# A hybrid encoder step on eight cores: weights in pieces of 512 columns with five staged, and decay matrices from rows of cumulative gates broadcast through memory

## The diff under test

- Where TensorE summed a full decay matrix, it now makes one product of 128 columns more in the gates' stage (`tiny`): cumulative gates as rows, one per head and tile. ScalarE copies them out (`ctr`), a DMA writes them to memory (`ctw`), another reads them back broadcast over all 128 partitions (`cbl`), GpSimd adds the mask (`cm`), and ScalarE takes four exponentials per tile, one a head, with the negative cumulative gate as bias. The stages `gu` and `dec` are gone.
- The weights of `w_in` are laid out in memory piece by piece: a piece still has 512 KB, but covers 2 x 128 rows of 512 columns, so that the columns are complete in eighths and no longer in quarters. Five pieces can be under way; two more staging buffers share their place with tiles of the recurrence.
- The slots of all stages are others, and blocks and tiles at the two ends have offsets of their own (`HEAD`, `TAIL`). Of the tables the diff shows those of the weights and tokens; those of the inverse and the recurrence also have new numbers.

```diff
-        "wc": (-61.1, -50.75, -44.75, -43.85, -43.4, -35.25, -35, -34.95, -27.45, -17.95, -17.2, -16.9, -16.6, -16.5, -16.2, -15.75, -15.65, -15.35, -12.65, -12.55, -12.05, -12.05, -12, -8.2, -3.1, 2.45, 4.7, 12.4, 13.35, 15.5, 22.8, 27.3, 32.2, 36, 38.25, 42.8, 49.8, 51.05, 51.75, 55.35)}
-FIRST = {"s0": (66.25, 0), "sbs": (66.75, 7), "s3x": (82.25, 4), "osx": (83.25, 0), "so": (75.5, 3)}
-
-PAIRS = {"q": [0, 2.25, 4.25, 11.25, 18.5, 20.75], "g": [5.75, 8.75], "z": [4.5, 12.75], "c": [24.5, 27.5],
-         "x": [26.75, 32.25], "b": [31.25, 44.75]}
+        "wc": [-97.15, -91.6, -81.65, -67.45, -32.25, -23.35, -16.6, -16.5, -13.7, -11.75, -2.75, 0.75, 1.1, 1.45, 2.9, 5.1, 6.3, 11.8, 12.4, 12.95, 13.15, 13.75, 14, 16.75, 18.05, 21.2, 24.85, 25.4, 26.75, 28.75, 29.85, 30.4, 35.45, 36.05, 39.35, 49.65, 57.55, 58.35, 59.05, 63]}
+FIRST = {"s0": (44.5, 6), "sbs": (65.25, 3), "s3x": (81.5, 5), "osx": (83.75, 0), "so": (84.75, 0)}
+
+HEAD = {"block": [-0.25, 0, 0], "token": [-8.25, -8.25, 0], "tile": [0, 0, 0, 0, 0]}
+TAIL = {"block": [0, -0.25], "token": [0, 0], "tile": [0, -0.25, -0.25, -0.25, 0]}
...
-WBLK = [2, 3, 1, 0]
-
-TOKENS = {"xsq": (-5.25, 1, 3), "hb": (13.25, 5.25, 6), "xt": (17.75, 2.5, 0), "hT": (19.25, 3, 3),
-          "gu": (30.75, 2, 6), "dec": (34, 1.25, 1), "dexp": (34, 6, 6), "xrs": (7.75, 16.25, 2),
-          "ab": (21.75, 15.75, 2), "abe": (24.25, 10, 5), "gexp": (28.75, 2.25, 4), "gg": (29, 9, 1),
-          "tiny": (28.75, 0, 8), "egx": (31.25, 4.25, 7)}
-SINGLE = ("xrs", "ab", "abe", "gexp", "gg", "tiny", "egx")
-
-AFTER = {"mm1": (0.25, 5), "ev": (2, 6), "hin": (1, 4), "hout": (5.25, 4), "tap": (2.25, 7), "conv0": (4, 5),
-         "conv1": (4.25, 1), "silu": (7, 0), "xtap": (0.5, 7), "xconv": (3.25, 1), "mixa": (8.25, 5),
-         "uh": (35.75, 5), "tq": (22, 5)}
+WBLK = [5, 6, 7, 3, 4, 1, 2, 0]
+NSTG = 5
+
+TOKENS = {"xsq": (-7.5, 0.5, 7), "hb": (13, 3.75, 8), "xt": (15.75, 3.25, 7), "hT": (16.25, 5.75, 2),
+          "cm": (35.25, 5.5, 3), "dexp": (43, 2, 5), "ctw": (28.25, 1, 1), "cbl": (33.5, 0.75, 6),
+          "xrs": (5, 20.25, 1), "ab": (25.25, 23.25, 5), "abe": (27.75, 18, 0), "gexp": (29.25, 8.25, 6),
+          "gg": (29.5, 1.25, 0), "tiny": (28.75, 2.5, 2), "egx": (30, 5.5, 3)}
+SINGLE = ("xrs", "ab", "abe", "gexp", "gg", "tiny", "egx", "ctw", "cbl")
...
-        if i + 3 < 40:
-            add(at, 9.1, "wl", i + 3)
+        if i + NSTG < 40:
+            add(at, 9.1, "wl", i + NSTG)
...
+    def edge(kind, i, n):
+        if i < len(HEAD[kind]):
+            return HEAD[kind][i]
+        return TAIL[kind][i - n] if i >= n - len(TAIL[kind]) else 0
+
     for b in range(nb):
-        p0 = 2 * SLOTS * (b - 1)
+        p0 = 2 * SLOTS * (b - 1) + edge("token", b, nb)
...
-        x0 = 2 * SLOTS * b
+        x0 = 2 * SLOTS * b + edge("block", b, nb)
...
-        a = SLOTS * t + START
+        a = SLOTS * t + START + edge("tile", t, 2 * nb - 1)
...
-    w_in = din("w_in", [D, DP])
+    w_in = din("w_in", [32, 128, 1024])
...
-        gU = [sb("gU%d" % i, [128, 4, 128]) for i in range(2)]
+        cb = sb("cb", [128, 2, 4, 128])
+        ctr = sb("ctr", [8, 128])
+        negc = [sb("negc%d" % i, [128, 8]) for i in range(2)]
+        rows = [nc.dram_tensor("rows%d" % i, [8, 128], F32).ap() for i in range(2)]
...
+        stA = sb("stA", [128, D])
+        stB = sb("stB", [128, D])
+        S32 = [sb("S320", [128, 4, 128]), stA[:, 0:512].rearrange("p (h i) -> p h i", h=4)]
+        ov = stA[:, 512:1024].rearrange("p (h i) -> p h i", h=4)
+        rr, zv, rv, mixG0 = [stB[:, k * 256:k * 256 + 256].bitcast(BF16).rearrange("p (h i) -> p h i", h=4)
+                             for k in range(4)]
+        mixG = [mixG0, sb("mixG1", [128, 4, 128], BF16)]
...
-                c0, k = WBLK[i // 8] * 1024, i % 8
-                return w_in[k * 128:(k + 1) * 128, c0:c0 + 1024], w_in_bf[:, k, c0:c0 + 1024], k
+                c0, k = WBLK[i // 4] * 512, 2 * (i % 4)
+                return w_in[i], w_in_bf[:, k:k + 2, c0:c0 + 512], k
             k = i - 32
             return w_out[k * 128:(k + 1) * 128, :], w_out_bf[:, k, :], None
 
         def wstage(i):
-            return [xres[:, 0, :], xres[:, 1, :], yt[:]][i % 3]
+            return [xres[:, 0, :], xres[:, 1, :], yt[:], stA[:], stB[:]][i % NSTG]
+
+        def wdone(i):
+
+            return 2 * i if i <= 32 else 32 + i
+
+        WALL = wdone(40)
...
+                elif st == "ctw":
+                    n = 4 * ntile(b)
+                    w.wait_ge(s["egx"], 3 * b + 3)
+                    w.wait_ge(s["d_cb"], 16 * max(b - 1, 0))
+                    e.dma_start(out=rows[b % 2][0:n, :], in_=ctr[0:n, :]).then_inc(s["d_ct"], 16)
+                elif st == "cbl":
+                    n = ntile(b)
+                    w.wait_ge(s["ident"], 4)
+                    w.wait_ge(s["d_ct"], 16 * b + 16)
+                    w.wait_ge(s["dexp"], 4 * first_tile(b))
+                    e.dma_start(out=cb[:, 0:n].rearrange("p j h i -> p (j h i)"),
+                                in_=rows[b % 2][0:4 * n, :].rearrange("r i -> (r i)").partition_broadcast(128)).then_inc(s["d_cb"], 16)
...
-                    w.wait_ge(s["wcv"], 8 * WBLK.index(c // 8) + 8)
+                    w.wait_ge(s["wcv"], 8 * WBLK.index(c // 4) + 8)
...
-                    e.matmul(out[:, 2 * n:24], lhsT=cs(C_ONE), rhs=gseg[:] if b == 0 else g, start=True,
-                             stop=True).then_inc(s["ring"], 1)
-                elif st == "dec":
-                    w.wait_ge(s["gu"], first_tile(b) + x + 1)
-                    out = bank(st, b, x)
-                    e.matmul(out[:], lhsT=cs(C_SSL if b == 0 else C_PSL), rhs=gU[x][:].rearrange("p h i -> p (h i)"),
-                             start=True, stop=False)
-                    e.matmul(heads(out), lhsT=ident[:], rhs=over_heads(mneg[0 if b == 0 else 1][:]), start=False,
+                    e.matmul(out[0:n, 32:160], lhsT=g, rhs=mi, start=True, stop=True)
+                    e.matmul(out[:, 2 * n:24], lhsT=cs(C_ONE, 1).to_broadcast([128, 128]), rhs=gseg[:] if b == 0 else g, start=True,
                              stop=True).then_inc(s["ring"], 1)
...
                 elif st == "egx":
+                    n = 4 * ntile(b)
                     w.wait_ge(s["ring"], taken("tiny", b, 0))
+                    w.wait_ge(s["d_ct"], 16 * b)
+                    e.copy(out=ctr[0:n, :], in_=bank("tiny", b, 0)[0:n, 32:160]).then_inc(s["egx"], 1)
+                    if b >= 2:
+                        w.wait_ge(s["dexp"], 4 * first_tile(b - 1))
+                    e.activation(out=negc[b % 2][:, 0:n], in_=bank("tiny", b, 0)[:, 0:n], func=AF.Copy, scale=-1.0).then_inc(s["egx"], 1)
                     if b >= 3:
                         w.wait_ge(s["ss32"], 16)
...
-                    w.wait_ge(s["ring"], taken("dec", b, x))
+                    w.wait_ge(s["cm"], n + 1)
+                    w.wait_ge(s["egx"], 3 * b + 3)
                     w.wait_ge(s["attn"], max(n - 2, 0))
                     w.wait_ge(s["gts"], max(n - 2, 0))
-                    e.activation(out=GTi[n % 3][:].rearrange("p h i -> p (h i)"), in_=bank("dec", b, x)[:],
-                                 func=AF.Exp).then_inc(s["dexp"], 1)
+                    for h in HS:
+                        e.activation(out=GTi[n % 3][:, h, :], in_=cb[:, x, h, :], func=AF.Exp,
+                                     bias=negc[b % 2][:, 4 * x + h:4 * x + h + 1]).then_inc(s["dexp"], 1)
...
-                    w.wait_ge(s["d_w%d" % (i % 3)], 16 * (i // 3 + 1))
+                    w.wait_ge(s["d_w%d" % (i % NSTG)], 16 * (i // NSTG + 1))
                     if k is None:
                         e.tensor_copy(out=dst, in_=wstage(i)).then_inc(s["wcv"], 1)
                     else:
-                        e.tensor_scalar(out=dst, in0=wstage(i), scalar1=lnpre_t[:, k:k + 1], scalar2=None,
-                                        op0=ALU.mult).then_inc(s["wcv"], 1)
+                        for j in range(2):
+                            e.tensor_scalar(out=dst[:, j, :], in0=half(wstage(i), j, 512), scalar1=lnpre_t[:, k + j:k + j + 1],
+                                            scalar2=None, op0=ALU.mult).then_inc(s["wcv"], 1)
...
-                elif st == "gu":
+                elif st == "cm":
+                    w.wait_ge(s["d_cb"], 16 * b + 16)
                     w.wait_ge(s["ident"], 4)
-                    w.wait_ge(s["g"], b + 1)
-                    if b > 1 or (b == 1 and x == 0):
-                        w.wait_ge(s["ring"], taken("dec", b - 1, x))
-                    e.tensor_tensor(out=gU[x][:], in0=over_heads(cs(C_SMI if b == 0 else C_PMI)),
-                                    in1=over_cols(gt[b % 2][:, x, :]), op=ALU.mult).then_inc(s["gu"], 1)
+                    e.tensor_tensor(out=cb[:, x], in0=cb[:, x], in1=over_heads(mneg[0 if b == 0 else 1][:]),
+                                    op=ALU.add).then_inc(s["cm"], 1)
...
```

(72 more changed lines are left out.)

9 lines of the change are left out of this document (2 added, 7 removed).

## What the kernel has to compute

```python
h = rmsnorm(x, ln_pre)
b_a, c_a, x_a, z_a, qkv, z_g, a_dec, b_beta = split(h @ w_in)      # 1024 -> 4104 columns
y_a = b_a * causal_conv3(c_a * x_a) * silu(z_a)
q, k, v = split(silu(causal_conv4(qkv)))                           # 4 heads of 128
q, k = l2norm(q), l2norm(k)
g = -exp(a_log) * softplus(a_dec + dt_bias); beta = sigmoid(b_beta)
# gated delta rule in blocks of c tokens, per head:
gb = cumsum(g)                                                     # inside a block
decay[i, j] = exp(gb[i] - gb[j]) if i >= j else 0
a_mat = strict_lower((k * beta) @ k.T * decay); t_mat = inverse(I + a_mat)
u, w = t_mat @ (v * beta), t_mat @ (k * beta * exp(gb))
attn = (q @ k.T) * decay; kdec = k * exp(gb[-1] - gb)
v_new = u - w @ S; o = (q * exp(gb)) @ S + attn @ v_new
S = S * exp(gb[-1]) + kdec.T @ v_new                               # block after block
y_g = rmsnorm(o, gdn_norm_w) * silu(z_g)
y = x + rmsnorm(concat(y_a, y_g) @ w_out, ln_post)
```

## Where the time went without the edit

| | before |
|---|---|
| median of 3 runs | 1914.0 us (1912.76 to 2102.46) |
| profiled execution: its time, and the span of its slowest core | 1915.69 us, 1914.1 us |
| busy: TensorE, VectorE, ScalarE, GpSimd | 91%, 82%, 66%, 47% |
| chain that ended last, by engine | PE 62%, DVE 12%, issue 12%, ACT 6%, DMA 4% |
| longest waits of TensorE | 46.7 us for `gseg` (VectorE), 41.3 us for `hb` (VectorE) |
| 8-column float32 product of the gates (L581), 2 records each | x64, 10.9 us |
| exponential of a decay matrix (L800), 128x512 | x65, 38.8 us, 597 ns each |
| DMA, issue to landing, 512 KB | `sb_xres<-w_in` 8.2 us, `yp<-sb_xres` 3.0 us |

### Its profile

How to read it: one execution, slowest core, us unless ns; L and a number is a source line. 1 busy time by engine, 2 the same in 40 slices (tenths; PEclk the granted TensorE clock), 3 DMA queues, 4 the chain that set the end, 5 groups by cost and what they waited for, 6 DMA issues and landing times.

```text
span 1914.1 us, 67013 instructions; the slowest of 8 cores (1885.3 to 1914.1 us)
## 1 busy us (share of the span) xinstructions
PE 1734.5 (91%) x22397; PEld 1342.6 (70%) x22397; DVE 1575.2 (82%) x3859; ACT 1258.7 (66%) x2749; POOL 908.3 (47%) x1485
## 2 busy tenths in 40 slices
PE   0179999999999999999999999999999999999973
PEld 0167777777777777777777777777777777777751
DVE  2377888888888888888888889888888888888872
ACT  0156667776677767776777777776677777777641
POOL 0033455445555455455554555445554555544541
PEclk9999999999999999999999999999999999999986
DMA  9961222212221222222222222222222222221113
GB/s 174 181 170 54 60 68 68 68 35 57 68 68 48 67 68 68 68 46 48 66 69 56 64 68 68 68 48 51 62 68 57 57 68 68 68 64 40 35 46 72
DMA packets 40816, 131.60 MB, mean 69 GB/s; under 512 B 4640, under 2 KB 10144, under 8 KB 40480
## 3 DMA queue, kind: packets, MB, share of 16 engines
q1 hardware_dynamic: 31120, 93.24, 16.9%
q0 software_dynamic: 9360, 34.08, 11.4%
HBM read 91.52 MB, written 35.79 MB: 67 GB/s over the span
## 4 chain that ended last, share of the span: by engine, by line
PE 62%; DVE 12%; issue 12%; ACT 6%; DMA 4%; POOL 1%; DVEq 1%; ACTq 0%; POOLq 0%; SPq 0%
PE ps_pP L559 29%; PE ps_pO L757 6%; PE ps_pT L757 6%; DVE sb_accq L959 4%; DMA sb_xres<-w_in 4%; PE ps_pP L588 3%; ACT sb_accq L819 3%; PE ps_pL L646 3%; PE ps_pP L550 2%; PE ps_pT L661 2%; PE ps_pL L651 1%; ACT sb_pre L809 1%; DVE sb_acc L983 1%; DVE sb_S L1063 1%; PE ps_pS L699 1%
## 5 line engine op out<-in xcount | busy, mean ns | idle before, releaser
L559 PE MATMUL ps_pP<-sb_hT,sb_w_in_bf 128*128 128x256 bf16 (+1 forms) x8448 | 1013.7, 273 | 30.7 <-ACT sb_sza L842 14.4
L559 PEld LDWEIGHTS ps_pP<-sb_hT,sb_w_in_bf 128*128 128x128 bf16 x8448 | 785.7, 98 | 136.8 <-issue 43.7
L959 DVE SCALAR_TENSOR_TENSOR sb_accq<-sb_pre,sb_prm,sb_accq 128x256 f32<-128x256 f32 (+1 forms) x1188 | 509.0, 496 | 45.3 <-ACT sb_accq L819 42.4
L860 ACT CAST sb_pq<-ps_pL 128x512 bf16<-128x512 f32 (+1 forms) x325 | 176.2, 542 | 37.5 <-PE ps_pL L651 22.7
L819 ACT ACTIVATE sb_accq<-sb_pre,sb_prm 128x256 f32<-128x256 f32 (+1 forms) x396 | 178.1, 498 | 17.1 <-POOL sb_pre L1153 1.5
L809 ACT COPY sb_pre<-ps_pP 128x512 f32<-128x512 f32 (+1 forms) x198 | 116.5, 588 | 85.8 <-PE ps_pP L559 85.5
L1211 POOL TENSOR_TENSOR sb_qsq<-sb_qkvT 128x512 bf16<-128x512 bf16 x65 | 67.8, 1042 | 190.9 <-ACT sb_qkvT L826 190.9
L1259 POOL TENSOR_TENSOR sb_rstd<-sb_va,sb_pw 128x1 f32<-128x1 f32 x65 | 36.1, 556 | 247.9 <-DVE sb_va L1095 247.9
L864 ACT CAST sb_yv<-ps_pL 64x256 bf16<-64x256 f32 x65 | 23.8, 366 | 181.2 <-PE ps_pL L668 181.2
L1034 DVE TENSOR_TENSOR sb_tm<-ps_pT,sb_tm 128x256 bf16<-128x256 f32 x260 | 109.1, 420 | 24.2 <-PE ps_pT L661 22.8
L826 ACT ACTIVATE sb_qkvT<-sb_accq 128x512 bf16<-128x512 f32 (+1 forms) x198 | 124.9, 631 | 5.4 <-DVE sb_accq L959 5.4
(11 more groups left out here) (176 smaller groups left out, 3659.5 us busy)
## 6 DMA issues: line engine op xcount, KB each, us to landing
sb_xt<-xp SPq DMA_DIRECT2D x32, 1024.0 KB, 7.3
sb_xres<-xp POOLq DMA_DIRECT2D x64, 512.0 KB, 6.0
yp<-sb_xres SPq DMA_DIRECT2D x64, 512.0 KB, 3.0
sb_xres<-w_in SPq DMA_DIRECT2D x22, 512.0 KB, 8.2
sb_yt<-w_in SPq DMA_DIRECT2D x10, 512.0 KB, 8.6
sb_xres<-w_out SPq DMA_DIRECT2D x5, 512.0 KB, 5.9
sb_yt<-w_out SPq DMA_DIRECT2D x3, 512.0 KB, 4.1
sb_xres<-sg SPq DMA_DIRECT2D x4, 256.0 KB, 6.4
```

What stands on the lines that cost most here:

```text
L559: ins = e.matmul(bank(kind, b, k)[:, hf * nt(b):(hf + 1) * nt(b)], lhsT=w_in_bf[:, kk, c * 128:(c + 1) * 128], rhs=hT[b % 2][:, kk, 0:nt(b ...
L860: e.copy(out=pq[x % 2][:, 0:n].rearrange("p k h i -> p (k h i)"), in_=pL[:, 0:256 * n]).then_inc(s["lqe"], 1)
L959: e.scalar_tensor_tensor(out=av[:, c], in0=pv[:, c, :, j:j + ln], scalar=cqw_t[:, c0 + c, j:j + 1], in1=av[:, c], op0=ALU.mult, op1=ALU.ad ...
```

## On the chip

The edit saved 5.8% of the run time.

| | before | after |
|---|---|---|
| median | 1913.72 us | 1804.11 us |
| ratio of the times, 95% interval | | 0.9425 [0.9403, 0.9446] |
| span of the slowest core, profiled run | 1914.1 us | 1802.3 us |
| busy: TensorE, VectorE, ScalarE, GpSimd | 91%, 82%, 66%, 47% | 93%, 89%, 72%, 53% |
| block 1's projections begin (slowest core) | 123.4 us | 86.4 us |

The account below looks back on a forecast made before the run. TensorE was taken to bound the kernel between start and end. From 1914 us, 74 us came off for the decay products (net 84 less 10 for new waits) and 10 for the start: 1830 us, range 1800 to 1862 us.

Parts of the forecast that it names:

- the start of the kernel: Start: six conversions ahead of the gates let block 0 run while weights arrive; block 1 begins 8 to 15 us sooner, 10 us.
- The main cause: Decay products leave TensorE: 96 us off, 12 us on for the new product, net 84 us less.
- That TensorE bounds the middle: From 600 to 900 us TensorE is busy 293 us of 300, so what leaves it shortens the run.
- The size of that term: Decay work on TensorE: net 84 us less, minus 10 us for new waits, leaves 74 us.
- new waits: Blocks' middle: VectorE goes from 88% to about 92%, so 10 us of the 84 us are left to waits.
- The step that failed: Weight load at the start: stays as it was, DMA share 0.95 and 1.01; last of w_in lands after 100 us.
- That more pieces add no bandwidth: Weight load at the start: more pieces under way add no bandwidth, with DMA engines at a share of 0.95 and 1.01.
- The way to the other side: Gate rows' store and broadcast load on SyncE's queue stop TensorE: 122 us back on 1815, about 1937 us; no separate chance.

## Afterwards

### Why the prediction was right, and where it was wrong

The kernel was forecast faster, at 1830 us with 1800 to 1862 us as the range, and took 1804.11 us instead of 1913.72: inside the range, 26 us under the likeliest value. Nearly all of that miss is one term, the start of the kernel.

**The main cause** is that the decay products left TensorE. A block falls from 53.63 to 51.48 us, and over 33 blocks that is 71 of the 110 us. With products of the same size put back into the kernel after, and nobody waiting for them, the kernel took 1869.9 us, 66 us more, and a block 53.57 us. The order that goes with it is part of the cause. With the products left out of the kernel before and its order kept, only 45 us came (1868.7 us), and TensorE then waited 18.1 us in 1300 for a copy of ScalarE that it had not waited for. With the whole decay put back on TensorE in the new order, the kernel took 1917.3 us, 113 us more than after, and TensorE waited 50 us in 1300 for the two banks of the ring, where it waits 19 in the kernel before and 4 in the kernel after.

**That TensorE bounds the middle** held. It is busy for 293 of 300 us before and 297 after, and of 76 us of products put back 66 came through, 87%. VectorE was forecast to go from 88% to about 92% there; it went to 94%, and the only new wait of TensorE for it was 5.4 us in 1300 (for `qm`).

**The size of that term** was forecast as 96 us of products off, 12 on, 10 lost to new waits: 74, against 71 measured. The sum came out with some luck, since two of its parts were wrong in opposite directions. The 96 us are the busy times of two groups added; from start to start the products take 1.17 us a tile, 76 us. The new product was priced right (0.32 us a block, 11 us). So 65 us left TensorE, and where 10 us were to be lost to new waits, about 6 us were gained, as what is left of the 71. The idle time of TensorE did fall, from 1.18 to 0.63 us a block between 300 and 1600 us. The decay's two turns a block in the ring went too, and the order is another; which of the two shortened the waits no run shows.

**The step that failed** is the start. The load was said to stay as it was, because the DMA engines were at a share of 0.95 and 1.01 of their time. The last of `w_in` was to land after 100 us, and block 1 could begin only 8 to 15 us sooner, for 10 us. It began 37 us sooner (86.4 and not 123.4 us), and the last weights of `w_in` were converted by 81 us, not 112. A share of 1.0 was read as the ceiling, but the engines moved 268 GB/s at a share of 0.88 after, where they had moved 178.

What held seven of the eight cores was the step between the rows of the weights in memory. With `w_in` of the kernel before stored as rows of 16384 bytes instead of 16416, and nothing else changed, the kernel took 1889.4 us, and with contiguous pieces alone 1887.3 us, at 246 GB/s: 26 us less, with block 1 begun at 98.3 us. That is 25 of the 37 us. The other 12 us came with the order, the smaller column ranges and the five pieces, near the 10 us that were forecast for the start. Of these, the old slots of the conversions in the kernel after cost 6.4 us, and three pieces under way (with the load of the sample states later) cost 8.2 us; they don't add up to 12, and the smaller ranges were not run alone. That more pieces add no bandwidth was also wrong, by little (242 GB/s with three, 268 with five). The trace before held the sign of it: core 3 ran the same program at 245 GB/s, began block 1 at 96.6 us and ended at 1885.3 us, 29 us before the slowest.

Why the step between rows costs so much stays open. Between 10 and 50 us of the kernel before, a packet of 4096 bytes took 356 ns on average on its slowest core and 231 ns on core 3, and 209 to 233 ns on every core with either other layout. Yet the median packet of core 3 took 159 ns, as with the other layouts. It isn't a property of the cores either: in other executions of the kernel before, other cores ended early.

The Trainium skill, "DMA: Bandwidth & Descriptors", section "How a descriptor splits into AXI transactions", says that a descriptor which doesn't start on a 256-byte boundary begins with a transaction from the boundary below it, with bytes fetched and not used. For 4096 bytes that is, as an estimate by that page, 17 transactions for 16. Of rows that follow each other at 16416 bytes (64 x 256 + 32), seven in eight start off such boundaries, and the runs agree in direction: 178 against 246 GB/s on the slow cores. But one transaction in sixteen is far less than that, and core 3 with the same rows shows no loss, so the rule alone doesn't explain the size.

**The way to the other side**, a store and a broadcast load in order on SyncE's queue that would stop TensorE, didn't occur. It was priced at 11 us together, a third of it in each of 33 blocks. The broadcast lands in 4.2 us, GpSimd waited for it three times in the run, and TensorE shows no wait for it. The 1937 us of that case were also built on a base of 1815 us that isn't worked out; on the forecast's own sum of 1830 us they would have been 1952.

### What to carry to other kernels

- When one engine is busy for 98% of a stretch, price what leaves it from start to start in the timeline, not by the busy sum of its groups, and count the turns of shared banks that leave with it. The same products were worth 45 us when left out in the old order, 66 us when put back in the new, and 113 us together with their turns in the ring at the slots of before.
- A DMA share of 1.0 says that the engines had packets under way all the time, not that the bytes can't come faster: here 1.01 went with 176 GB/s, and 0.88 with 268. Before calling a load bound by bandwidth, compare the GB/s of all cores, and look at the step between the rows that it reads.

### What the runs showed of the hardware that had not been expected

- The step between rows of a weight in memory: with 16416 bytes six of eight cores loaded 512 KB pieces at 175 to 179 GB/s in the first 50 us, one at 201 and one at 245; with 16384 bytes or contiguous pieces, three under way, all had 235 to 259. Which cores are slow changes from one execution to the next.
- A float32 product of 128 columns (2 records) takes 0.32 us from start to start, the one of 8 columns ahead of it 0.29 us (999.72 to 1000.01): in this row of products most of the time doesn't depend on the columns.
- On ScalarE an exponential of 128 columns with a bias of its own per partition took 448 ns, but four in a row 1.33 us (86.3 us / 65), against 0.60 us for one of 512 columns. The four read `cb`, the one had read a bank of PSUM.
